# The mLSTM's decay rows of a hybrid encoder trunk: turned from a stride-0 column instead of multiplied out of a scaled identity

## The chip, the cores and the metric

The kernel runs on one core of one Trainium2 chip. The metric is the device time of one execution in microseconds (us). The engines are named as the profile names them: PE is TensorE, PEld its weight loads, DVE is VectorE, ACT is ScalarE, POOL is GpSimd, SP is the queue that issues most DMAs. All matrices are float32. The large projections are done as three fp32r products of rounded parts, high by high, high by low and low by high.

## The reference

Two layers of an encoder over 256 tokens of width 1024. Each layer normalises its input, makes one wide projection for four token mixers (a gated DeltaNet "a", a neighbourhood attention "b", a grouped-query attention "c" and an mLSTM "d"), gates and projects each mixer's output, merges the four and adds one output projection to the residual. What matters here is the mLSTM, both directions, four heads, chunks of 64 tokens:

```python
bcum = jnp.cumsum(lf.reshape(B, H, N, C), axis=-1)
...
def step(carry, inp):
    c_st, n_st, m_st = carry
    q_n, k_n, v_n, ig_n, b_n = inp
    d_log = jnp.where(causal, b_n[..., :, None] - b_n[..., None, :] + ig_n[..., None, :], -jnp.inf)
    m_inter = b_n + m_st[..., None]
    m = jnp.maximum(jnp.max(d_log, axis=-1), m_inter)
    s = jnp.einsum('bhid,bhjd->bhij', q_n, k_n) * jnp.exp(d_log - m[..., None])
    ...
```

Apart from terms that are constant along a row, `d_log` at (i, j) is the column index's number `ig_j - b_j`, masked. The kernel holds `av = ig - b` as a column (a token on each partition, one value for each head) and needs it as rows: every partition must have all 128 values of `av` along its free dimension.

## The kernel before

Tokens lie on the 128 partitions, as two tiles of two chunks. A step s (0 to 3) pairs one chunk of the forward with one of the backward scan, so that all four heads of both directions are done in one 128-partition tile. For each engine the order of its work within a layer is written out by hand as a string of step names, in the table `ORDER` (lines 124 to 209); both layers use the same strings. Synchronisation is by semaphores written by hand; each engine runs its list strictly in order, so a step that waits holds everything behind it on that engine.

The projections run through a weight stream: SP loads a 128x512 block of weights into a ring of six (L694), ACT rounds it to its high part (`split`, L1271), DVE subtracts to get the low part (`split`, L1563), and PE multiplies (L764 to L766). A ring slot is loaded again once its split is done, a place for parts is rounded again once PE has used it. So the stream follows PE. PE's list interleaves these products with the small products of the mixers.

The steps that the change and the prediction speak of:

- `d_rows(s)` makes the decay rows of step s. POOL multiplies the identity by `av` of each head, which gives four 128x128 diagonal matrices side by side in `prob` (128x512, tile "mid" of the profile; L2128). PE multiplies them by a matrix of ones (a constant in "tab"; L1128), so that every partition of the bank `mb[s % 2]` gets the diagonal as a row. DVE then adds the mask, takes a maximum by half and a maximum by row (L1910 to L1912). POOL does `d_rows.0` and `d_rows.1` early, among its steps of the DeltaNet; `d_rows.2` and `d_rows.3` reuse `prob`, so they wait until PE has used steps 0 and 1. PE does `d_rows.0` and `.1` each between two pieces of projection, and `.2` and `.3` in a row.
- `d_max` (DVE, L1915 to L1931) runs a maximum over the steps, and `b_score` (PE L1082 and L1086, DVE L1885 and L1887, ACT L1486) is the score of the neighbourhood attention, next on DVE's list.
- `t1(s, n)`, `update(s, n)` (POOL L2058, PE L948, ACT L1276, then PE L959 and L964, DVE L1715) are rounds of the DeltaNet's triangular inverse; `kd(s)` (POOL L2081) scales its keys; `scan_v`, `scan_o` (PE L1002 to L1029, DVE L1735 and L1726) are its scan.
- `turn4` (L758) turns four 128x128 blocks by PE's transpose with the identity, which the kernel uses in many places.

Of the kernel before, what the change touches and what calls it, by code (L numbers as in the profile page):

```python
# [9 lines left out]
ALU = mybir.AluOpType  # L10
# [3 lines left out]
P = 128  # L14
# [48 lines left out]
def constants():  # L63

    i = np.arange(P)
    same = (i[:, None] // C) == (i[None, :] // C)
    lo = (i[:, None] < C) & same
    hi = (i[:, None] >= C) & same
    le, ge = i[:, None] <= i[None, :], i[:, None] >= i[None, :]

    before = [(lo & le) | (hi & ge), (lo & ge) | (hi & le)]
    eye = np.eye(P, dtype=bool)
    out = {"ident": eye, "ones": np.ones((P, P))}
    for k in range(2):
        out[f"cum{k}"] = before[k]
        out[f"after{k}"] = before[1 - k] & ~eye
        out[f"mask{k}"] = np.where(before[1 - k], 0.0, -BIG)
    out["half0"] = np.repeat(i[:, None] < C, P, axis=1)
    out["half1"] = np.repeat(i[:, None] >= C, P, axis=1)
    out["same"] = same  # L80
    fold = lambda a: np.concatenate([a[0:C, 0:C], a[C:P, C:P]])
    out["eyes"] = fold(eye)
    for k in range(2):
        out[f"half_mask{k}"] = fold(out[f"mask{k}"])
    for n in range(LEVELS):
        for k in (1, 0):
            b = (i % C) >> n
            down = (b[:, None] % 2 == 1) & (b[None, :] == b[:, None] - 1)
            level = (lo & down) | (hi & down.T) if k == 0 else (lo & down.T) | (hi & down)
            out[f"level{k}_{n}"] = fold(level)  # L90
    tokens = np.stack([np.concatenate([np.arange(C) + C * c for c in CHUNKS[t]]) for t in range(NT)])
    m = HD // 4
    inv = (np.float32(10000.0) ** (-np.arange(m, dtype=np.float32) / np.float32(m))).astype(np.float32)
    row = (tokens // GRID).astype(np.float32)[..., None] * inv
    col = (tokens % GRID).astype(np.float32)[..., None] * inv
    cos = np.concatenate([np.cos(row), np.cos(row), np.cos(col), np.cos(col)], -1)
    sin = np.concatenate([-np.sin(row), np.sin(row), -np.sin(col), np.sin(col)], -1)
    out["cos"] = cos.transpose(1, 0, 2).reshape(P, NT * HD)
    out["sin"] = sin.transpose(1, 0, 2).reshape(P, NT * HD)
    c = np.arange(GRID)  # L100
    c0 = np.clip(c - WIN // 2, 0, GRID - WIN)
    win = (c[None, :] >= c0[:, None]) & (c[None, :] < c0[:, None] + WIN)
    out["window"] = np.tile(np.where(win, 0.0, -BIG), (2, 1))

    return {k: np.asarray(v, np.float32) for k, v in out.items()}


def const_layout():
    at, where = 0, {}
    for name, a in constants().items():  # L110
# [82 lines left out]
        scale.0  # L193
    """, """
        scale.1 rope cols a_norm diagonal.0 diagonal.1 diagonal.2 rows.0 rows.1 t1.0.1 c_prep t1.1.1 t1.0.2 t1.1.2 t1.0.3 t1.1.3 t1.0.4 t1.1.4 t1.0.5
        diagonal.3 rows.2 t1.1.5 rows.3 uw.0 qd.0 kd.0 uw.1 qd.1 t1.2.1 scan_o.0 t1.3.1 d_rows.0 t1.2.2 d_rows.1 kd.1 t1.3.2 t1.2.3 t1.3.3 uw.2 qd.2
        t1.2.4 t1.3.4 scan_o.1 t1.2.5 t1.3.5 d_prep kd.2 uw.3 qd.3 b_prep scan_o.2 a_sum scan_o.3 d_rows.2 d_rows.3 d_m d_scan.0 add:branch:2,0@0
        d_step.0 add:branch:2,0@1 d_step.1 d_step.2 d_step.3 d_scan.1 add:branch:2,1@0 d_scan.2 add:branch:2,1@1 add:branch:1,0@0 d_scan.3
        add:branch:1,0@1 d_sum add:branch:1,1@0 add:branch:1,1@1 add:branch:3,0@0 add:branch:3,0@1
    """, """  # L200
# [75 lines left out]
def build(nc, x_in, norm_g, w_in, conv_a, dn_a_log, dn_dt_bias, dn_norm_g, na_q_norm, na_k_norm, na_rpb,  # L276
          ga_q_norm, ga_k_norm, ml_i_bias, ml_f_bias, ml_norm_g, w_branch, w_out, table, out):
    ctx = ExitStack()
    with ctx:
# [278 lines left out]
        rms_y = sem("rms_y", 2)  # L558
        y_ready = sem("y_ready", 8)
        ones_ready = sem("ones_ready", 1)  # L560
        diag2_ready = sem("diag2_ready", 4)
        m_args = sem("m_args", 4)
        m_exp = sem("m_exp", 2)
        m_terms = sem("m_terms", 3)
# [33 lines left out]
        def products_done(kind, arg):  # L598

            return weights_used, unit_of(kind, arg, depth(kind) - 1) + 1  # L600
        ident, ones = K("ident"), K("ones")
        PARAMS = 10

        def xt_of(s):
# [116 lines left out]
        with nc.Block() as block:  # L721
# [24 lines left out]
            for layer in range(DEPTH):  # L746
# [5 lines left out]
                def _(pe):  # L752
# [370 lines left out]

                    def d_rows(s):
                        j = s % 2
                        pe.wait_ge(*at(diag2_ready, s + 1))
                        pe.wait_ge(*room(mb[j], ("a", s)))
                        mm(mb[j].t[:, :], ones, prob[:, j].rearrange("p g n -> p (g n)"), start=True, stop=True).then_inc(mb[j].full, 1)  # L1128

                    def d_turn(s):  # L1130
                        j = s % 2
# [872 lines left out]
                def _(pool):  # L2004
# [113 lines left out]
                        pool.wait_ge(*released(("pj", "d", 0, 0)))  # L2118
                        pool.memset(vaug[:, :, :, HD:HD + 1], 1.0).then_inc(ones_ready, 1)

                    def d_rows(s):
                        j = s % 2
                        if s == 0:
                            pool.wait_ge(*released(("y", "c", 1)))
                        if s >= 2:
                            pool.wait_ge(*filled(("a", s - 2)))
                        dg = prob[:, j].rearrange("p g n -> p (g n)")
                        pool.tensor_tensor(heads(dg, H), over(ident, H), along(av[:, s], P), ALU.mult).then_inc(diag2_ready, 1)  # L2128

                    def d_m():  # L2130
                        pool.wait_ge(*at(m_exp, 2))
                        pool.wait_ge(*at(ones_ready, 1))
# [25 lines left out]
                    def scale(t, of=layer):  # L2158
# [5 lines left out]

                    run("POOL", scale=scale, next_scale=lambda t: scale(t, layer + 1), rope=make_rope, cols=cols, diagonal=diagonal, a_norm=a_norm, rows=rows,
                        t1=t1, uw=uw, qd=qd, kd=k_decayed, scan_o=scan_o, a_sum=lambda: sum_rms("a"), d_sum=lambda: sum_rms("d"), c_prep=c_prep, b_prep=b_prep,
                        d_prep=d_prep, d_rows=d_rows, d_m=d_m, d_step=d_step, d_scan=d_scan, add=add)


# [17 lines left out]
```

## Time and profile before

| What | Value |
|---|---|
| Median of 3 runs | 962.58 us (962.46 to 967.27) |
| The profiled execution's own time | 968.08 us |
| Its span | 966.0 us |
| PE busy | 903.6 us (94%) |
| DVE busy | 660.0 us (68%) |
| ACT busy | 496.8 us (51%) |
| POOL busy | 208.6 us (22%) |
| Granted PE clock, mean | 0.988 |

The profile is of one execution. Its time is 5.5 us above the median and near the highest of the three runs; 2.1 us of it lie outside the span. Times in the rows below are microseconds from the start of the span. Layer 0 runs from about 27 to 495 us, layer 1 from there to the end. A PE record's duration includes the depth of the pipeline: what an instruction costs the stream is the distance from its start to that of the next instructions, not its own duration.

### The profile page before, as it was taken

How to read it: one execution, taken by the hardware profiler on the slowest of the kernel's cores; microseconds unless marked ns; L12 is line 12 of the kernel's file. 1: busy time of each engine (PE TensorE's matmuls, PEld its weight loads, DVE VectorE, ACT ScalarE, POOL GpSimd, SP SyncE). 2: the span in 40 equal slices, each digit the busy share in tenths (PEclk: the TensorE clock that was granted, in tenths of full speed). 3: DMA queues.
4: the chain of work that ended last, by engine and by line, in shares of the span. 5: the costliest groups of instructions: out<-in, count | busy, mean ns of one | idle time of the engine just before them, and what ended most of it. 6: DMA issues, size and time to landing. Idle time of an engine off the chain costs nothing.

```text
span 966.0 us, 18557 instructions
## 1 busy us (share of the span) xinstructions
PE 903.6 (94%) x7206; PEld 745.9 (77%) x7206; DVE 660.0 (68%) x1205; ACT 496.8 (51%) x997; POOL 208.6 (22%) x220
## 2 busy tenths in 40 slices
PE   0899989999999999999999999899999999999998
PEld 0798868787778788877879887687777777887786
DVE  0579895656437888568766989655644777875874
ACT  1546753554445466535545666344543555655452
POOL 0201521135240100322120122213334010032310
PEclk9999999999999999999989999899999999999999
DMA  7473544434339535548657346343333693443764
GB/s 214 128 231 114 179 136 130 116 91 127 118 92 215 142 98 174 143 132 213 201 153 227 101 161 208 91 131 89 88 111 110 164 208 99 142 144 100 216 196 109
DMA packets 101964, 141.03 MB, mean 146 GB/s; under 512 B 31102, under 2 KB 45558, under 8 KB 101750
## 3 DMA queue, kind: packets, MB, share of 16 engines
q1 hardware_dynamic: 97995, 138.76, 49.7%
q10 hardware_dynamic: 3883, 1.10, 0.6%
q8 instruction: 58, 0.95, 0.4%
q14 instruction: 28, 0.23, 0.1%
HBM read 136.67 MB, written 7.27 MB: 149 GB/s over the span
## 4 chain that ended last, share of the span: by engine, by line
PE 72%; DVE 15%; ACT 3%; DMA 3%; ACTq 2%; POOL 2%; issue 2%; SPq 1%; POOLq 0%; DVEq 0%
PE pj L764 14%; PE pj L766 13%; PE pj L765 13%; DVE w_low L1563 5%; PE pair L758 4%; PE mb L764 4%; PE mb L766 3%; PE mb L765 3%; DMA ring<-in_w_in 2%; DVE big L1632 2%; PE pair L964 2%; ACTq L719 2%; PE mb L1104 1%; PE pair L959 1%; PE mb L758 1%
## 5 line engine op out<-in xcount | busy, mean ns | idle before, releaser
L1563 DVE TENSOR_TENSOR w_low<-ring,w_high 128x512 fp32r<-128x512 f32 x460 | 324.4, 747 | 85.1 <-ACT w_high L1271 84.0
L1271 ACT ACTIVATE w_high<-ring 128x512 fp32r<-128x512 f32 x460 | 277.2, 629 | 189.0 <-PE pj L766 120.9
L764 PE MATMUL pj<-w_high,h_high 128*128 128x512 f32 x584 | 238.4, 408 | 4.9 <-DVE w_low L1563 4.9
L766 PE MATMUL pj<-w_high,h_low 128*128 128x512 f32 x584 | 228.4, 391 | 0.0
L765 PE MATMUL pj<-w_low,h_high 128*128 128x512 f32 x584 | 228.2, 391 | 0.0
L764 PEld LDWEIGHTS pj<-w_high,h_high 128*128 128x128 f32 x584 | 110.0, 188 | 33.0 <-DVE w_low L1563 7.0
L766 PEld LDWEIGHTS pj<-w_high,h_low 128*128 128x128 f32 x584 | 109.8, 188 | 24.1
L765 PEld LDWEIGHTS pj<-w_low,h_high 128*128 128x128 f32 x584 | 110.3, 189 | 21.0 <-issue 0.5
L1276 ACT ACTIVATE big<-pair 128x512 f32<-128x512 f32 (+2 forms) x136 | 61.1, 481 | 78.7 <-PE pair L948 47.1
L2058 POOL TENSOR_TENSOR big<-big,tab 128x256 f32<-128x256 f32 x40 | 35.4, 894 | 127.8 <-PE pair L948 70.3
L2156 POOL TENSOR_TENSOR zbuf<-zbuf,mid 128x512 f32<-128x512 f32 x20 | 30.5, 1532 | 102.8 <-DVE mid L1977 102.8
L1715 DVE TENSOR_TENSOR big<-big,pair 128x512 f32<-128x512 f32 x32 | 21.3, 682 | 39.6 <-PE pair L964 39.6
L764 PE MATMUL mb<-w_high,h_high 128*128 128x512 f32 x112 | 45.3, 405 | 0.0
L766 PE MATMUL mb<-w_high,h_low 128*128 128x512 f32 x112 | 43.7, 390 | 0.0
L765 PE MATMUL mb<-w_low,h_high 128*128 128x512 f32 x112 | 43.6, 389 | 0.0
L758 PE MATMUL pair<-tab,mid 128*128 128x128 f32 x80 | 14.2, 325 | 30.1 <-DVE mid L1572 30.1
L765 PE MATMUL pj<-h_low,w_high 128*128 128x256 f32 x128 | 36.2, 283 | 0.0
L766 PE MATMUL pj<-h_high,w_low 128*128 128x256 f32 x128 | 36.2, 283 | 0.0
L764 PE MATMUL pj<-h_high,w_high 128*128 128x256 f32 x128 | 36.2, 283 | 0.0
L758 PEld LDWEIGHTS pair<-tab,mid 128*128 128x128 f32 x80 | 10.5, 164 | 33.2 <-issue 28.1
L764 PE MATMUL pj<-w_high,y_high 128*128 128x512 f32 x88 | 35.7, 405 | 0.0
L766 PE MATMUL pj<-w_high,y_low 128*128 128x512 f32 x88 | 34.4, 391 | 0.0
(291 smaller groups left out, 1621.5 us busy)
## 6 DMA issues: line engine op xcount, KB each, us to landing
ring<-in_w_in SPq DMA_DIRECT2D x368, 256.0 KB, 3.4
ring<-in_w_branch SPq DMA_DIRECT2D x64, 256.0 KB, 3.3
ring<-in_w_out SPq DMA_DIRECT2D x32, 256.0 KB, 3.3
big<-skew SPq DMA_DIRECT2D x32, 128.0 KB, 4.9
skew<-lines SPq DMA_DIRECT2D x16, 224.0 KB
out_x<-btm SPq DMA_DIRECT2D x8, 256.0 KB, 3.9
btm<-out_x SPq DMA_DIRECT2D x8, 256.0 KB, 5.6
tab<-in_table SPq DMA_DIRECT2D x1, 1408.0 KB, 12.3
```

The costliest lines, as they stand in the source:

```text
L719: queue.dma_start(dst, src[None, :].to_broadcast([P, src.shape[0]])).then_inc(params_in, 16)
L758: last = tr(bank.t[0:width, k * P:(k + 1) * P], v, ident)
L764: mm(o, r32(a), r32(b), start=start, stop=False, skip_group_check=True)
L765: mm(o, r32(a), r32(b_low), start=False, stop=False, skip_group_check=True)
L766: return mm(o, r32(a_low), r32(b), start=False, stop=stop, skip_group_check=True)
L964: last = mm(b.t[rows_of(r), c:c + C], sT1[rows_of(r), j, h], xt_of(s)[rows_of(r), h], start=True, stop=True)
L1271: f(r32(part(u, 0)), ring[:, u % RAW], ACT.Copy).then_inc(w_rounded, 1)
L1276: f(dst, view(bank_of(key).t), ACT.Copy, scale=scale).then_inc(bank_of(key).free, 1)
L1563: tt(r32(part(u, 1)), ring[:, u % RAW], part(u, 0), ALU.subtract).then_inc(w_split, 1)
L1715: tt(v, v, b.t[:, lo:lo + 2 * H * C], ALU.subtract).then_inc(b.free, 1)
L2058: pool.tensor_tensor(sLm[:, j].rearrange("p (k h) n -> p k h n", k=2), sLT[:, j].rearrange("p (k h) n -> p k h n", k=2), both, ALU.mult)\
L2156: pool.tensor_tensor(m, m, gact[i % 2][:, t], ALU.add).then_inc(merge_done, 1)
```

## The change

The POOL step `d_rows` and its four entries in POOL's list are gone, with its semaphore and the constant of ones (the constants' table is 128 columns narrower, 64 KB of its 1408 KB load). PE's `d_rows(s)` stands where it stood, but turns, for each head, `av`'s column, read with stride 0 as a 128x128 matrix whose columns are all the same, so that each row of the result is the column itself. It waits for `av` instead of for POOL.

```diff
-    out = {"ident": eye, "ones": np.ones((P, P))}
+    out = {"ident": eye}
...
                     def d_rows(s):
                         j = s % 2
-                        pe.wait_ge(*at(diag2_ready, s + 1))
+                        pe.wait_ge(*at(terms_ready, 3))
                         pe.wait_ge(*room(mb[j], ("a", s)))
-                        mm(mb[j].t[:, :], ones, prob[:, j].rearrange("p g n -> p (g n)"), start=True, stop=True).then_inc(mb[j].full, 1)
+                        turn4(mb[j], [along(av[:, s], P)[:, h] for h in range(H)])
...
-                    def d_rows(s):
-                        j = s % 2
-                        if s == 0:
-                            pool.wait_ge(*released(("y", "c", 1)))
-                        if s >= 2:
-                            pool.wait_ge(*filled(("a", s - 2)))
-                        dg = prob[:, j].rearrange("p g n -> p (g n)")
-                        pool.tensor_tensor(heads(dg, H), over(ident, H), along(av[:, s], P), ALU.mult).then_inc(diag2_ready, 1)
```

POOL's list, in the DeltaNet of layer 0, from `t1.2.1` and `t1.3.1` (L2058 x2) over `d_rows.0`, `t1.2.2`, `d_rows.1` and `kd.1` to `t1.3.2` and `t1.2.3`. Before:

```order
35 L2075 TENSOR_TENSOR big<-big,small 128x512
36 L2058 TENSOR_TENSOR big<-big,tab 128x256 x2
37 L2128 TENSOR_TENSOR mid<-tab,small 128x512
38 L2058 TENSOR_TENSOR big<-big,tab 128x256
39 L2128 TENSOR_TENSOR mid<-tab,small 128x512
40 L2081 TENSOR_TENSOR big<-big,small 128x512
41 L2058 TENSOR_TENSOR big<-big,tab 128x256 x3
```

And after (lines of the file are one or more lower there: L2058 is L2057, L2081 is L2080):

```order
35 L2074 TENSOR_TENSOR big<-big,small 128x512
36 L2057 TENSOR_TENSOR big<-big,tab 128x256 x3
37 L2080 TENSOR_TENSOR big<-big,small 128x512
38 L2057 TENSOR_TENSOR big<-big,tab 128x256 x3
39 L2067 TENSOR_TENSOR big<-big,small 128x512
```

The two identity products are gone, and `t1.2.2` and `kd.1` follow `t1.3.1` at once.

PE's list at `d_rows.2` and `d_rows.3` of layer 0, between a piece of the projection `branch:0,0` and one of `gate:2,0`. Before:

```order
1224 L765 MATMUL mb<-w_low,y_high 128x512
1225 L766 MATMUL mb<-w_high,y_low 128x512
1226 L1128 MATMUL pair<-mid,tab 128x512 x2
1227 L764 MATMUL pj<-w_high,h_high 128x512
1228 L765 MATMUL pj<-w_low,h_high 128x512
```

And after:

```order
1224 L764 MATMUL mb<-w_low,y_high 128x512
1225 L765 MATMUL mb<-w_high,y_low 128x512
1226 L757 MATMUL pair<-tab,small 128x128 x8
1227 L763 MATMUL pj<-w_high,h_high 128x512
1228 L764 MATMUL pj<-w_low,h_high 128x512
```

Two products of 512 columns became eight turns of 128 columns, in the same place; nothing else on PE moved.

## Rows read from the trace of the kernel before

**Rows 1.** The page, part 1: busy time, share, instructions of PE.

```profile
PE 903.6 (94%) x7206; PEld 745.9 (77%) x7206; DVE 660.0 (68%) x1205; ACT 496.8 (51%) x997; POOL 208.6 (22%) x220
```

**Rows 2.** PE by line, L1128 (ns min/median/max, first and last start).

```profile
L1128 PEld LDWEIGHTS pair<-mid,tab x16: 187/188/189, 316.2 to 797.2; 128*128 128x128 f32 x16
L1128 PE MATMUL pair<-mid,tab x16: 590/591/592, 316.4 to 797.7; 128*128 128x512 f32 x16
```

**Rows 3.** Timeline of PE at d_rows.0, layer 0 (start us, us, ...).

```profile
316.40 1.02 PE L1128 MATMUL pair<-mid,tab 128*128 128x512 f32 x2
...
317.50 0.40 PE L765 MATMUL mb<-w_low,h_high 128*128 128x512 f32 x1
```

**Rows 4.** Timeline of PE at a turn4 between projections, layer 0.

```profile
442.38 0.60 PE L758 MATMUL mb<-tab,big 128*128 128x128 f32 x4
...
443.05 0.40 PE L765 MATMUL pj<-w_low,y_high 128*128 128x512 f32 x1
```

**Rows 5.** The chain of work that ended last, at a b_score of layer 0.

```profile
339.08 0.45 PE pair L1082 x2
```

**Rows 6.** Timeline of POOL, DeltaNet of layer 0.

```profile
224.34 1.04 POOL L2128 TENSOR_TENSOR mid<-tab,small 128x512 f32<-128x512 f32 x1
225.34 0.74 POOL L2058 TENSOR_TENSOR big<-big,tab 128x256 f32<-128x256 f32 x1
226.04 1.49 POOL L2128 TENSOR_TENSOR mid<-tab,small 128x512 f32<-128x512 f32 x1
227.49 1.49 POOL L2081 TENSOR_TENSOR big<-big,small 128x512 f32<-128x512 f32 x1
228.94 2.33 POOL L2058 TENSOR_TENSOR big<-big,tab 128x256 f32<-128x256 f32 x2
```

**Rows 7.** Timeline of DVE, the same stretch.

```profile
224.54 1.28 DVE L1735 COPY big<-mb 128x512 f32<-128x512 f32 x2
225.74 7.29 DVE L1563 TENSOR_TENSOR w_low<-ring,w_high 128x512 fp32r<-128x512 f32 x7
232.95 1.27 DVE L1715 TENSOR_TENSOR big<-big,pair 128x512 f32<-128x512 f32 x2
```

**Rows 8.** Timeline of DVE, layer 0, while POOL does nothing.

```profile
283.14 3.10 DVE L1563 TENSOR_TENSOR w_low<-ring,w_high 128x512 fp32r<-128x512 f32 x5
```

**Rows 9.** Timeline of PE, the stretch of rows 6 and 7.

```profile
226.76 0.69 PE L948 MATMUL pair<-big 64*64 64x64 f32 x32
...
227.72 0.39 PE L765 MATMUL pj<-w_low,h_high 128*128 128x512 f32 x1
...
231.95 1.09 PE L1002 MATMUL mb<-big 128*64 128x128 f32 x16
233.77 1.06 PE L948 MATMUL pair<-big 64*64 64x64 f32 x32 [0.72 <-DVE big L1715]
...
235.09 0.40 PE L765 MATMUL pj<-w_low,h_high 128*128 128x512 f32 x1
```

**Rows 10.** Timeline of PE, the same place in layer 1.

```profile
703.76 1.06 PE L948 MATMUL pair<-big 64*64 64x64 f32 x32 [0.72 <-DVE big L1715]
```

**Rows 11.** Timeline of DVE at the first b_score of layer 0.

```profile
336.17 0.69 DVE L1885 SCALAR_TENSOR_TENSOR mid<-pair,big 128x512 f32<-128x512 f32 x1 [0.52 <-PE pair L1086]
```

**Rows 12.** POOL by line, L2128.

```profile
L2128 POOL TENSOR_TENSOR mid<-tab,small x8: 1043/1270/1492, 224.3 to 791.1; 128x512 f32<-128x512 f32 x8
```

**Rows 13.** Timeline of PE, late in layer 0: its longest wait behind the turns.

```profile
436.77 0.50 PE L764 MATMUL pj<-w_high,h_high 128*128 128x512 f32 x1 [1.72 <-DVE w_low L1563]
```

**Rows 14.** Busy time by stretch: PE, PEld, DVE, ACT, POOL, granted clock, DMA share, GB/s.

```profile
310.00:316.00 6.00, 5.66 (x38) 4.86 (x37) 4.58 (x7) 4.56 (x9) 0.14 (x1) 1.00 0.84 193
...
495.00:507.00 12.00, 11.05 (x41) 8.71 (x40) 6.39 (x10) 3.58 (x8) 4.72 (x9) 0.72 0.30 87
```

More of the change, by code:

```diff
@@ L195 @@
         scale.1 rope cols a_norm diagonal.0 diagonal.1 diagonal.2 rows.0 rows.1 t1.0.1 c_prep t1.1.1 t1.0.2 t1.1.2 t1.0.3 t1.1.3 t1.0.4 t1.1.4 t1.0.5
-        diagonal.3 rows.2 t1.1.5 rows.3 uw.0 qd.0 kd.0 uw.1 qd.1 t1.2.1 scan_o.0 t1.3.1 d_rows.0 t1.2.2 d_rows.1 kd.1 t1.3.2 t1.2.3 t1.3.3 uw.2 qd.2
-        t1.2.4 t1.3.4 scan_o.1 t1.2.5 t1.3.5 d_prep kd.2 uw.3 qd.3 b_prep scan_o.2 a_sum scan_o.3 d_rows.2 d_rows.3 d_m d_scan.0 add:branch:2,0@0
+        diagonal.3 rows.2 t1.1.5 rows.3 uw.0 qd.0 kd.0 uw.1 qd.1 t1.2.1 scan_o.0 t1.3.1 t1.2.2 kd.1 t1.3.2 t1.2.3 t1.3.3 uw.2 qd.2
+        t1.2.4 t1.3.4 scan_o.1 t1.2.5 t1.3.5 d_prep kd.2 uw.3 qd.3 b_prep scan_o.2 a_sum scan_o.3 d_m d_scan.0 add:branch:2,0@0
         d_step.0 add:branch:2,0@1 d_step.1 d_step.2 d_step.3 d_scan.1 add:branch:2,1@0 d_scan.2 add:branch:2,1@1 add:branch:1,0@0 d_scan.3
@@ L560, in build @@
         ones_ready = sem("ones_ready", 1)
-        diag2_ready = sem("diag2_ready", 4)
         m_args = sem("m_args", 4)
@@ L600, in products_done @@
             return weights_used, unit_of(kind, arg, depth(kind) - 1) + 1
-        ident, ones = K("ident"), K("ones")
+        ident = K("ident")
         PARAMS = 10
@@ L2166, in _ @@
                         t1=t1, uw=uw, qd=qd, kd=k_decayed, scan_o=scan_o, a_sum=lambda: sum_rms("a"), d_sum=lambda: sum_rms("d"), c_prep=c_prep, b_prep=b_prep,
-                        d_prep=d_prep, d_rows=d_rows, d_m=d_m, d_step=d_step, d_scan=d_scan, add=add)
+                        d_prep=d_prep, d_m=d_m, d_step=d_step, d_scan=d_scan, add=add)
 _INS = ["x", "norm_g", "w_in", "conv_a", "dn_a_log", "dn_dt_bias", "dn_norm_g", "na_q_norm", "na_k_norm", "na_rpb",
```

## The prediction

> **What bounds the kernel now.** I read the page's busy times first: PE is busy 903.6 us of a span of 966.0, 94% [rows 1]. Then I went through PE's timeline for every wait of over 0.15 us. Between the DeltaNet and the end of a layer there are few, so almost everywhere an instruction taken off PE's stream is worth its length, and an instruction off another engine is worth something only where it feeds one of those few waits. So two questions decide: what does d_rows cost PE before and after, and does POOL's part of it feed a wait of PE?
>
> **The products on PE.** Before, one d_rows is a float32 product of 512 columns; the trace has it as two records, 16 in all for eight products [rows 2]. Records overlap, so I take distances between starts. From the start of L1128 to the start of the second following product (L765) are 317.50 - 316.40 = 1.10 us [rows 3]. After, it is a turn4. One stands between the same kind of products at 442.38, and there the same distance is 443.05 - 442.38 = 0.67 us, with four records, one for each turn [rows 4]. The difference is 0.43 us for each d_rows, eight in the kernel: **3.4 us**. PE has no wait in front of these products and they are fed early, so this lies on its stream in full. The new wait, for av, is over long before (DeltaNet steps that ran a hundred microseconds earlier waited for the same signal), so nothing queues behind it. The wait for room in the bank is the same as before and shows no idle time.
>
> The trace has no turn whose source is read with stride 0. The nearest row on PE is the mask product of b_score, whose moving operand repeats 64 columns eight times: two products of 512 columns take 0.45 us [rows 5], as much as two plain ones at 0.23. Repeating addresses costs nothing there, so I take zero for the lower and likeliest end. For the other end I double the pitch of a turn: 0.11 us on each of the 32, 3.5 us in all, which would eat this term. A gain from the repeat has no reason, since the stream already moves at the pitch of plain turns.
>
> The Trainium skill, "SBUF — State Buffer", section "Door 1: The DMA port swizzle", says that consecutive accesses within one 16-byte line run at full bandwidth; by it the stride-0 read costs nothing, and the sum stays as it is. No row here shows such a line's effect on PE's weight load.
>
> **POOL's identity products in the DeltaNet.** POOL has eight, of 1.04 to 1.49 us [rows 12]. POOL is not the bound, but look at what DVE does beside them. At 225.74 DVE starts seven splits that take until 232.95, 7.2 us [rows 7]; while POOL is idle a split follows the last by (3.10 - 0.69) / 4 = 0.60 us [rows 8], and seven take 4.2. The extra 3.0 us fall together with d_rows.1, kd.1 and two t1 of POOL, which run from 226.04 to 231.27, and the 512-element ones take 1.49 us there instead of 1.04 [rows 6]. So the two engines take turns when both read SBUF with two operands. Behind the splits on DVE stand the two updates L1715, and PE waits for them: 0.72 us before the 32 records at 233.77, which then take longer too. From their start to the next L765 pass 1.32 us, while the same group at 226.76 needs 0.96 [rows 9]. The stall is 0.72 + 0.36 = 1.08 us, and layer 1 has the same wait [rows 10].
>
> After the change POOL goes from t1.3.1 (ends 224.3) straight to t1.2.2 (0.70) and kd.1, 225.04 to 226.04, mostly beside DVE's copies out of PSUM, beside which d_rows.0 took only 1.04. That leaves some 0.3 us of kd.1 and twice 0.7 us for t1.3.2 and t1.2.3 in the way of the splits: 225.74 + 4.2 + 0.3 + 1.4 = 231.6 for the first L1715, 232.3 and 232.9 for the ends of the two. PE ends the scan's L1002 at 231.95 + 1.09 = 233.04, and uses the second update 0.3 us later still. Both are there, so the stall goes whole: 2 x 1.08 = **2.2 us**. What is late next there is PE's own L1002. The price could be less: if ACT's rounding holds the last split, up to nothing.
>
> By the Trainium skill, "SBUF — State Buffer", section "SBUF: two separate sides", whichever of a GpSimd operation and a VectorE operation with two SBUF inputs comes first holds the shared ports for its whole length and the other blocks. The rows agree with that, 1.49 against 1.04 us on POOL. By it d_rows.1 alone gives back 1.04 us to the splits, and the sum above is the same.
>
> **d_rows.2 and d_rows.3 on POOL** ran beside five splits at 319.66. DVE gets some 0.85 us back before the second d_rows. Nothing comes of it directly, since DVE's next meeting with PE is the first b_score, where it waited 0.52 us for PE [rows 11]. But it matters as cover: PE arrives there 4 x 0.43 = 1.7 us earlier, and DVE, freed of 0.85, is about 0.3 us late instead of 0.5 early. The turn of the probabilities behind it has about 0.9 us of slack, so I cost this at nothing; without the cover it would be 0.2 to 0.4 us a layer.
>
> **The smaller table** is 64 KB of a load that runs in the first 20 us; at most 0.3 us, taken as nothing.
>
> **The sum** is 3.4 + 2.2 = 5.6 us off the profiled execution's 968.08, so 962.5 for it. The median of the runs is 962.58, 5.5 lower than that execution; the same difference from the median gives **957.0 us**, 0.58% less. A measurement of this kernel tells about 0.5% from no change, 4.8 us, so the forecast lies only just beyond that, at 957.8.
>
> **The rivals.**
> 1. Only PE's term comes. The seven splits are held by something else (rounding by ACT, other POOL work shifting into them) and the stall stays. 962.6 - 3.4 = 959.1. For it: the splits have 1.4 us of POOL work in them still. Against: the slack of 0.4 to 0.7 us above.
> 2. Only the stall's term comes. PE's gain at the turns is taken up by a later wait, or a turn of this source is run as two records like a plain product. 962.6 - 2.2 = 960.4. For it: PE waits 1.72 us late in the layer [rows 13], behind a DVE that is full there. Against: that chain starts from a product of PE and moves with it, and the weight stream follows PE.
> 3. The stride-0 load costs double: 962.6 - 5.6 + 3.5 = 960.5.
> 4. Neither term arrives, the change doing nothing for the time: 962.6.
> 5. Slower: the turns lower the clock. Where PE has the lower of its levels a stretch of 12 us has 0.72 of the full clock, a loss of 12 x 0.28 = 3.4 us [rows 14]. If each of the three places of turns in a layer brought one such loss, six would cost 20 us against 5.6 won: 977. It decides from the second such loss on. Against it stands the granted clock of 1.00 from 310 to 316 us, where 24 turns follow each other [rows 14]; the new ones are four or eight in a row.
>
> The Trainium skill, "TensorE: Matmul & The Clock Gate", section "Part 4: PE-mode transpose", says that transposes do not count as busy for the clock in the way products do. That is rival 5's rule; the full clock beside 24 turns speaks against its mattering here.
>
> **How the numbers follow.** The forecast 0.64, of which three quarters (0.48) lie below 957.8; its own range is 955.5 to 958.5. Rival 1 gets 0.12, rivals 2 and 3 0.07 each, rival 4 0.05 and rival 5 0.05. Faster by over 0.5%: 0.48. Within it: 0.16 + 0.12 + 0.07 + 0.07 + 0.05 = 0.47. Slower: 0.05. The range of 954.6 to 962.2 takes in rivals 1 to 3 and leaves out 4, 5 and a small tail below, some 0.15.
>
> **What would show it.** In the changed kernel's profile a d_rows on PE should be four records, 0.67 us from its first start to the second next product; more says rival 3. The seven splits should take under 6 us, the wait of 0.72 before L948 should be gone and the 32 records should be followed by L765 after 0.96; if they are not, rival 1. PE's later waits should be the old ones, no longer; else rival 2. The granted clock should stay at 1.00 behind the turns. The prediction is wrong if PE's stream shows a new wait between 330 and 345 us, where I count on 0.9 us of slack.

## The result, and the profile after

| What | Before | After |
|---|---|---|
| Median, 20 runs of either | 965.13 us (962.46 to 968.82) | 961.12 us (956.88 to 966.36) |
| Ratio of after to before | | 0.9963, 95% interval [0.9947, 0.998] |
| The profiled execution's own time | 968.08 us | 956.88 us |
| Its span | 966.0 us | 954.9 us |
| Granted PE clock, mean | 0.988 | 0.994 |

The changed kernel is 4.0 us faster, 0.37%. The forecast was 957.0 us and 0.58%, so the size was wrong: too much gain in the sum, and a starting point from three runs (962.58) where the median of twenty is 965.13.

The page of the changed kernel, its span and its part 1:

```profile
span 954.9 us, 18581 instructions
PE 893.0 (94%) x7222; PEld 740.1 (78%) x7222; DVE 656.6 (69%) x1205; ACT 497.5 (52%) x997; POOL 193.3 (20%) x212
```

PE is 10.6 us less busy than in [rows 1], and the two spans differ by 11.1 us. That is far more than the medians differ by, so the first thing to read is how much of it is the change at all. Busy time by stretch of the kernel before, round the start of layer 1 and through its projections (busy us and instructions of PE, PEld, DVE, ACT and POOL, granted clock, DMA share, GB/s):

```profile
480.00:515.00 35.00, 32.60 (x152) 26.76 (x151) 21.00 (x33) 17.38 (x36) 6.53 (x12) 0.90 0.45 133
515.00:620.00 105.00, 97.14 (x798) 85.95 (x797) 90.17 (x207) 58.65 (x114) 20.96 (x22) 0.95 0.52 160
```

The same stretches of the changed kernel:

```profile
480.00:515.00 35.00, 32.60 (x176) 27.20 (x175) 23.34 (x36) 17.98 (x36) 7.02 (x12) 1.00 0.51 155
515.00:620.00 105.00, 99.08 (x886) 85.87 (x888) 94.01 (x214) 63.94 (x127) 20.32 (x24) 1.00 0.54 166
```

The last figures but two are the granted clock. By them the execution before lost at most 35 x 0.10 + 105 x 0.05 = 8.8 us to the clock there (an estimate: PE doesn't work all the time), the one after nothing. Between the same two instructions, the start of layer 1 (493.84 before, 493.17 after) and its first wait before L1029 (691.86 and 683.14), the changed kernel's PE takes 8.0 us less. Of these, 1.8 us are a shorter wait at one turn4 (2.65 us instead of 4.45), and whether that one comes from the clock isn't shown. From 20 to 160 us the clock is the other way round (0.98 before, 0.96 after), which PE's timeline shows as 0.4 us: the first wait before L1029 comes at 221.87 before and at 222.28 after. So most of the 11 us lie at places that the change doesn't touch. In a second execution of the changed kernel the clock of the second stretch is 0.95 again. The spans can't be compared as wholes, and I compare stretches of PE's timeline between the same two instructions instead.

PE's timeline of the changed kernel at the places that the prediction spoke of (start us, us, engine, line, operation, [wait before it <- what ended it]; lines are one lower than before):

```profile
233.33 0.69 PE L947 MATMUL pair<-big 64*64 64x64 f32 x32
...
234.29 0.40 PE L764 MATMUL pj<-w_low,h_high 128*128 128x512 f32 x1
...
315.61 0.60 PE L757 MATMUL pair<-tab,small 128*128 128x128 f32 x4
...
316.28 0.39 PE L764 MATMUL mb<-w_low,h_high 128*128 128x512 f32 x1
...
328.33 0.60 PE L757 MATMUL pair<-tab,mid 128*128 128x128 f32 x4
...
329.67 0.63 PE L757 MATMUL pair<-tab,mid 128*128 128x128 f32 x4 [0.74 <-DVE small L1910]
330.23 0.71 PE L1119 MATMUL pair<-big 64*128 64x128 f32 x8
331.77 0.71 PE L1119 MATMUL pair<-big 64*128 64x128 f32 x8 [0.83 <-ACT big L1275]
```

Three things stand here. The wait of 0.72 us before the 32 records is gone, and they are followed by the next product after 0.96 us instead of 1.32 [rows 9]. A d_rows is four turns and takes 316.28 - 315.61 = 0.67 us, the distance of [rows 4] to the hundredth, so the stride-0 read costs nothing. And at 329.67 there is a wait that the kernel before didn't have: 0.74 us in front of the second four turns of `d_prep`, for DVE's reduce L1910. Layer 1 has the same.

DVE's timeline of the changed kernel:

```profile
226.15 5.61 DVE L1562 TENSOR_TENSOR w_low<-ring,w_high 128x512 fp32r<-128x512 f32 x7
231.72 1.39 DVE L1714 TENSOR_TENSOR big<-big,pair 128x512 f32<-128x512 f32 x2
...
318.87 3.09 DVE L1562 TENSOR_TENSOR w_low<-ring,w_high 128x512 fp32r<-128x512 f32 x5
...
328.83 0.69 DVE L1910 TENSOR_REDUCE small<-pair 128x8 f32<-128x512 f32 x1
```

POOL's timeline of the changed kernel, in the stretch of [rows 6]:

```profile
224.07 1.43 POOL L2057 TENSOR_TENSOR big<-big,tab 128x256 f32<-128x256 f32 x2 [4.54 <-ACT big L1419]
225.45 1.05 POOL L2080 TENSOR_TENSOR big<-big,small 128x512 f32<-128x512 f32 x1
227.75 2.26 POOL L2057 TENSOR_TENSOR big<-big,tab 128x256 f32<-128x256 f32 x2 [1.25 <-PE pair L947]
```

The seven splits take 5.61 us instead of 7.29 [rows 7], and the five at 318.87 take 3.09, the pace of [rows 8]. In the kernel before they start at 319.66 and take 3.94, and POOL's timeline there is:

```profile
317.50 1.22 POOL L2128 TENSOR_TENSOR mid<-tab,small 128x512 f32<-128x512 f32 x1 [7.37 <-PE pair L1128]
321.13 1.32 POOL L2128 TENSOR_TENSOR mid<-tab,small 128x512 f32<-128x512 f32 x1 [2.40 <-PE pair L1128]
```

Only d_rows.3 runs beside the five splits; d_rows.2 has ended at 318.72, before the first of them. So the 0.85 us are those of one product.

Now the new wait. The second four turns of `d_prep` go into bank `mb[1]`, which holds the decay rows of step 3 until DVE's reduce has read them. In the kernel before, DVE's timeline has that reduce here:

```profile
330.47 0.69 DVE L1911 TENSOR_REDUCE small<-pair 128x8 f32<-128x512 f32 x1
```

and PE's timeline, in the same place, all eight turns without a gap and then a short wait for ACT:

```profile
330.87 1.07 PE L758 MATMUL pair<-tab,mid 128*128 128x128 f32 x8
332.15 0.71 PE L1120 MATMUL pair<-big 64*128 64x128 f32 x8 [0.21 <-ACT big L1276]
```

The reduce ended at 331.16, and the fifth turn was due about 331.3 (330.87 and four turns of 0.11). In the changed kernel the turn that waits starts 0.15 us behind the end of the reduce (328.83 + 0.69 = 329.52, and 329.67), so before, too, it couldn't have started ahead of 331.31. The bank came free just in time: no idle time, and no slack either. After the change PE is 4 x 0.43 = 1.72 us earlier there and DVE only 3.94 - 3.09 = 0.85, so PE is 0.87 us early, and 0.74 of that shows as the wait. The old wait of 0.21 us for ACT behind the turns is gone in return, so that some 0.6 us a layer are lost.

Three stretches of PE's timeline hold most of what the kernels differ in: S1 between two waits of the DeltaNet's scan (L1029, from 222 to 253 us), S2 from the turns at 311 us to the second group of masked products (L1120, 333.70 before, 331.77 after), S3 from there to the wait of [rows 13], all in us per layer. "Sum" is the two layers' S1, S2 and S3 against before. The last columns are ratios of medians.

| Kernel | S1 | S2 | Bank wait | S3 | Sum | Ratio | 95% interval |
|---|---|---|---|---|---|---|---|
| before | 31.02 | 21.84 | none | 103.07 | 0 | 1 | |
| after | 29.84 | 20.70 | 0.74 | 103.12 | -4.5 | 0.9963 | [0.9947, 0.998] |
| again | 29.84 | 20.71 | 0.74 | 103.11 | -4.5 | 0.9956 | [0.9939, 0.9972] |
| e1, turns only | 31.05 | 21.56 | 1.29 | 103.07 | -0.5 | 1.0008 | [0.9984, 1.0033] |
| e2, POOL later | 29.84 | 21.84 | none | 103.07 | -2.4 | 0.9983 | [0.9968, 0.9998] |
| e3, rows first | 29.84 | 20.09 | none | 103.07 | -5.9 | 0.9931 | [0.9913, 0.9949] |
| e12, e3 again | 29.85 | 20.10 | none | 103.07 | -5.8 | 0.9919 | [0.9903, 0.9935] |
| e6, memset | 30.00 | 20.72 | 0.69 | 103.09 | -4.2 | 0.9946 | [0.9916, 0.9975] |
| e8, turns twice | 29.84 | 22.01 | none | 103.08 | -2.0 | 0.9954 | [0.9934, 0.9974] |
| e7, turns, POOL later | 29.84 | 21.56, 21.96 | 1.29 | 104.58, 105.97 | +1.9 | 1.0013 | [0.9986, 1.004] |
| e9, e7 and rows first | 29.85 | 20.36 | 0.41, 0.35 | 103.14 | -5.2 | 0.9932 | [0.9909, 0.9956] |
| e10, bank 0.6 later | 29.84 | 21.45 | 1.50, 1.33 | 103.11, 104.58 | -1.6 | 0.9986 | [0.9964, 1.0008] |
| e11, products, bank 1.8 later | 31.02 | 23.73 | 2.05 | 104.61, 104.63 | +6.9 | 1.0036 | [1.0012, 1.0059] |

Of the changed kernel's 4.5 us, S1 gives 2 x 1.18 and S2 2 x 1.14, and S3 takes back 2 x 0.05. Of 966 us that is a ratio of 0.9953, inside both intervals. The 11 us between the two profiled executions are these 4.5 and the 8.0 of layer 1, less the 0.4 ahead of S1 and 1.2 that the changed kernel's profile is longer at the end of layer 0: 10.9 of 11.1.

Two places outside the three stretches differ as well. The end of layer 0, from the wait of [rows 13] to the next layer's first wait for DVE, takes 57.07 and 57.32 us in the two profiles of the kernel before and 57.11 in e11, which like it has both PE's products and POOL's in their old places, and 57.6 to 59.0 in all eleven others (58.28 and 57.76 in the changed kernel), at a clock of 1.00 in each. And e2, e7 and e9 are 0.16 us a layer longer between the DeltaNet and S2, where they have POOL's two moved products; the "sum" leaves that out.

### The profile page after: what moved, and what is told of

The parts are those of the page before. It is cut to its first block, busy times and chain, and to the rows that moved or that the text cites. A ratio compares the mean times of both kernels' runs of the same rounds, so it can differ in the third digit from the quotient of the medians.

```text
span 954.9 us, 18581 instructions
## 1 busy us (share of the span) xinstructions
PE 893.0 (94%) x7222; PEld 740.1 (78%) x7222; DVE 656.6 (69%) x1205; ACT 497.5 (52%) x997; POOL 193.3 (20%) x212
## 4 chain that ended last, share of the span: by engine, by line
PE 72%; DVE 15%; ACT 4%; DMA 2%; issue 2%; ACTq 2%; POOL 2%; SPq 1%; POOLq 0%; DVEq 0%
PE pj L763 15%; PE pj L765 14%; PE pj L764 13%; DVE w_low L1562 4%; PE pair L757 4%; PE mb L763 3%; PE mb L765 3%; PE mb L764 3%; PE pair L963 2%; DVE big L1631 2%; ACTq L718 2%; PE mb L1103 1%; DMA ring<-in_w_in 1%; PE pair L958 1%; ACT w_high L1270 1%
## 5 line engine op out<-in xcount | busy, mean ns | idle before, releaser
L1562 DVE TENSOR_TENSOR w_low<-ring,w_high 128x512 fp32r<-128x512 f32 x460 | 320.3, 736 | 82.8 <-ACT w_high L1270 81.6
L2057 POOL TENSOR_TENSOR big<-big,tab 128x256 f32<-128x256 f32 x40 | 35.3, 896 | 129.4 <-PE pair L947 71.6
L1714 DVE TENSOR_TENSOR big<-big,pair 128x512 f32<-128x512 f32 x32 | 21.5, 682 | 37.4 <-PE pair L963 37.3
```

The lines of the kernel that those rows point to most:

```text
L1562: tt(r32(part(u, 1)), ring[:, u % RAW], part(u, 0), ALU.subtract).then_inc(w_split, 1)
L1714: tt(v, v, b.t[:, lo:lo + 2 * H * C], ALU.subtract).then_inc(b.free, 1)
L2057: pool.tensor_tensor(sLm[:, j].rearrange("p (k h) n -> p k h n", k=2), sLT[:, j].rearrange("p (k h) n -> p k h n", k=2), both, ALU.mult)\
```

## The experiments

**The changed kernel and the kernel before, once more.**

> The changed kernel once more. Theory A (two gains, one given back in part): in each layer 1.1 us come from the stall behind VectorE's seven splits and 1.1 to 1.2 us from the shorter d_rows on TensorE, of whose 1.72 us some 0.6 go to a new wait of 0.74 us at the turns of d_prep, since the bank that they fill is freed by VectorE's d_rows.3. Both layers give 4.6 us, a ratio of 0.995. Theory B (a transfer takes part of it): the end of layer 0, where the ring waits for its weights, gives back another 1.2 us, as in the one profile so far; then the ratio is 0.9965 and the wait for weights there is longer here than in the kernel before, in every profile.

Measured: 961.55 us against 965.77. The wait is 0.74 us in both layers again.

> The kernel before once more, for its trace. Theory A: the same 31.01, 21.84 and 103.07 us in the three stretches of each layer, and in the last stretch of layer 0 (from the wait of 1.72 us to the turns of the merged rows) anything from 29.1 to 30.3 us, as it hangs on transfers. Theory B (the change lengthens that stretch by letting the weights be asked for at a worse time): 29.1 us again, where the changed kernels had 29.8 to 30.3.

Measured: 966.01 us against 966.14 of its other runs, ratio 1.0 [0.9979, 1.0022]; that is what no change looks like here. The end of layer 0 behind S3 holds waits of ACT for loads of `w_branch`. I had thought that it might take some of the gain. Its first part, to the turns of the merged rows, is 29.11 and 29.37 us before, 30.33 and 29.81 after, and 29.86 and 31.07 for the same edit e3. So it is some 0.8 us shorter in the kernel before than in the changed one on average, but two profiles of one kernel differ by up to 1.2. Whether it gives back up to about 1 us of the gain stays open; these figures lean that way.

**e1: the turns alone.** POOL keeps its identity products, which nothing reads.

```diff
-                        mm(mb[j].t[:, :], ones, prob[:, j].rearrange("p g n -> p (g n)"), start=True, stop=True).then_inc(mb[j].full, 1)
+                        turn4(mb[j], [along(av[:, s], P)[:, h] for h in range(H)])
```

> The kernel before with the turns on TensorE alone: GpSimd still makes its identity products and TensorE still waits for them, but turns the column instead. Theory A: the stall of 0.72 us before L948 stays in both layers, the seven splits take 7.3 us, the three places of d_rows cost 0.43 us less each product, and a wait appears at d_prep that gives back 0.6 us or more (VectorE has not even the relief beside the five splits, so up to 1.4). 1.0 to 2.3 us faster than before, ratio 0.998 to 0.999. Rival (all of the gain is TensorE's shorter products, the identity products cost nothing): 4 us or more faster, ratio 0.996.

Measured: ratio 1.0008 [0.9984, 1.0033], no gain where 1.0 to 2.3 us were expected. PE's timeline of e1, at the DeltaNet's stall and at `d_prep`:

```profile
234.66 1.06 PE L948 MATMUL pair<-big 64*64 64x64 f32 x32 [0.72 <-DVE big L1715]
...
332.18 0.63 PE L758 MATMUL pair<-tab,mid 128*128 128x128 f32 x4 [1.29 <-DVE small L1911]
```

The stall of the DeltaNet is untouched. PE's 1.72 us a layer are there and nearly all lost again: S2 is shorter by 0.28 only, and 1.29 us stand as the wait for the bank. Without POOL's relief DVE isn't 0.85 us earlier, so PE runs into it by that much more: the first four turns, too, start 0.28 us late, right behind the reduce of d_rows.2 (330.12), and the second four the rest. Nearly nothing of the larger term of the sum comes without the part that the prediction costed at nothing.

**e2: POOL's products moved, nothing else.** POOL does d_rows.0 and .1 behind the DeltaNet's rounds; PE keeps its products.

```diff
-... scan_o.0 t1.3.1 d_rows.0 t1.2.2 d_rows.1 kd.1 t1.3.2 ... b_prep scan_o.2 a_sum scan_o.3 d_rows.2
+... scan_o.0 t1.3.1 t1.2.2 kd.1 t1.3.2 ... b_prep scan_o.2 d_rows.0 d_rows.1 a_sum scan_o.3 d_rows.2
```

> The kernel before with GpSimd's d_rows.0 and d_rows.1 moved out of the DeltaNet's rounds to behind scan_o.2, where GpSimd is idle and VectorE has slack; TensorE's ones products stay. Theory A: the seven splits take 5.6 us instead of 7.3, the stall before L948 is gone in both layers, 2.2 us faster than before, ratio 0.9977; nothing changes from 316 to 345 us. Rival (all of the gain is TensorE's): no gain, the stall stays or moves.

Measured: ratio 0.9983 [0.9968, 0.9998]. DVE's timeline of e2:

```profile
227.64 5.60 DVE L1563 TENSOR_TENSOR w_low<-ring,w_high 128x512 fp32r<-128x512 f32 x7
```

PE's timeline of e2, where the 0.72 us stood:

```profile
234.82 0.69 PE L948 MATMUL pair<-big 64*64 64x64 f32 x32
```

S1 is 29.84, as in the changed kernel, and S2 is that of before. So the stall's term is POOL's two early products and nothing else: 1.18 us a layer. Their new place isn't free: the five splits of [rows 8] take 3.94 us beside them instead of 3.10, and PE's stream is 0.16 us longer there, which leaves some 2.1 us, a ratio of 0.9979.

**e3: the changed kernel with DVE's decay rows ahead of two splits**, to bring the bank free earlier.

```diff
-        ... take:branch:0,0@0 split+2 d_rows.2 d_rows.3 split+1 d_max
+        ... take:branch:0,0@0 d_rows.2 d_rows.3 split+3 d_max
```

> The changed kernel with VectorE's d_rows.2 and d_rows.3 put ahead of the two splits that stood in front of them. Theory A: the bank of d_rows.3 comes free 1.0 to 1.2 us earlier, the wait of 0.74 us at d_prep's turns goes (0.21 us of the old wait for ScalarE may come back), 0.5 to 0.7 us a layer, 1.0 to 1.4 us faster than the changed kernel: ratio to the kernel before 0.9935 to 0.994. Rival (the wait at d_prep is for something else, or the gain is taken up behind it): the same time as the changed kernel.

Measured: 959.63 us, ratio 0.9931 [0.9913, 0.9949]; it beats both kernels. DVE's timeline of e3, the reduce that frees the bank:

```profile
327.01 0.69 DVE L1910 TENSOR_REDUCE small<-pair 128x8 f32<-128x512 f32 x1
```

PE's timeline of e3 at `d_prep`:

```profile
327.36 1.11 PE L757 MATMUL pair<-tab,mid 128*128 128x128 f32 x8
328.64 0.72 PE L1119 MATMUL pair<-big 64*128 64x128 f32 x8 [0.17 <-ACT big L1275]
```

All eight turns run in one go again, and S2 is 21.84 - 20.09 = 1.75 us shorter than before: the whole of 4 x 0.43. This settles the cause. The missing 0.6 us a layer of the changed kernel were the bank, and the bank hung on the place of two splits in DVE's list.

A second time, on another chip:

> The changed kernel with DVE's d_rows.2 and d_rows.3 ahead of the two splits, once more. If the loss at the turns of d_prep (0.74 us of wait a layer in the changed kernel) is all that the order change takes back, the ratio to the kernel before is 0.9952 - 2 x 0.61 / 966 = 0.994, against 0.996 of the changed kernel; seen once at 0.9931. If that value was luck, 0.996.

Measured: 959.84 us against 967.05, ratio 0.9919 [0.9903, 0.9935]. That is below the 0.994 that the stretches give; 1 to 2 us of e3's gain are not in S1 to S3, and I haven't found them. The granted clock of the executions, 0.993 (e3) and 0.989 (e12) in the median against 0.989 and 0.988 of the kernel before, is higher by enough for some of it, which doesn't show that it is the cause.

**e6: e1 with POOL's product replaced by a write.** POOL writes zeros into the tile that nobody reads, in the same places of its list.

```diff
-                        pool.tensor_tensor(heads(dg, H), over(ident, H), along(av[:, s], P), ALU.mult).then_inc(diag2_ready, 1)
+                        pool.memset(dg, 0.0).then_inc(diag2_ready, 1)
```

> The kernel before with turns on TensorE, and on GpSimd, at the places of its four identity products, a memset of the same 128x512 tile, which reads nothing (the tile is no longer used by TensorE, so the result is the same). Theory A (shared reading ports): a memset takes no turn with VectorE's splits, so the seven splits take 5.6 to 6.2 us, the stall of 0.72 us before L948 is gone, and the wait at d_prep is 0.74 us as in the changed kernel, not 1.29: some 4 us faster than before, ratio 0.995 to 0.997. Rival (what counts is that GpSimd is occupied, so that its later steps come late): the stall stays and the kernel is like the one with turns alone, ratio 0.999 to 1.001.

Measured: ratio 0.9946 [0.9916, 0.9975], and no stall in the DeltaNet. POOL's timeline of e6:

```profile
227.76 0.54 POOL L2128 MEMSET mid<- 128x512 f32 x1
228.25 1.34 POOL L2081 TENSOR_TENSOR big<-big,small 128x512 f32<-128x512 f32 x1
```

DVE's timeline of e6:

```profile
228.01 6.24 DVE L1563 TENSOR_TENSOR w_low<-ring,w_high 128x512 fp32r<-128x512 f32 x7
```

The splits take 1.05 us less than beside the products [rows 7], which is the length of one product that nobody holds up (1.04, [rows 6]). What is left above 5.61 is kd.1, which the two writes push into the splits: it starts 0.24 us behind the first of them here, and 0.70 ahead of it in the changed kernel. But the write itself lies beside the splits for 0.3 us only. The five splits of the decay rows are the cleaner place. DVE's timeline of e6 there:

```profile
320.89 3.09 DVE L1563 TENSOR_TENSOR w_low<-ring,w_high 128x512 fp32r<-128x512 f32 x5
```

And POOL's:

```profile
321.53 0.53 POOL L2128 MEMSET mid<- 128x512 f32 x1 [2.65 <-PE pair L758]
```

The write lies wholly inside the splits, and they take 3.09 us, as in the changed kernel, where POOL does nothing. A product in the same place cost them 0.85. So it is not POOL at work that holds DVE, but POOL reading. The Trainium skill, "SBUF — State Buffer", section "Who interferes with whom", says that a VectorE instruction with two SBUF inputs contends with a GpSimd instruction that reads SBUF and not with one that only writes it; the trace agrees (3.09 us beside the write, 3.94 beside the product).

**e8: e3 with every turn of the decay rows done twice**, to measure the disputed cost by itself where nothing waits.

```diff
+                        for h in range(H):
+                            tr(mb[j].t[:, h * P:(h + 1) * P], along(av[:, s], P)[:, h], ident)
                         turn4(mb[j], [along(av[:, s], P)[:, h] for h in range(H)])
```

> The changed kernel with VectorE's d_rows.2 and d_rows.3 first (the fastest so far), and each d_rows turned twice into the same bank, so eight turns for four. Theory A: a turn of the stride-0 column costs TensorE 0.11 us and its stream is worth its whole length here: 0.44 us for each of eight d_rows, 1.75 us a layer, 3.5 us slower than that kernel (959.6), so 963 and a ratio of 0.997; the stretch from 310 to 330 us is 21.8 us instead of 20.09. Rival (slack beside it): less than 2 us slower.

Measured: ratio 0.9954 [0.9934, 0.9974]. PE's timeline of e8 at d_rows.0:

```profile
316.61 0.60 PE L1128 MATMUL pair<-tab,small 128*128 128x128 f32 x4
317.04 0.60 PE L757 MATMUL pair<-tab,small 128*128 128x128 f32 x4
...
317.71 0.39 PE L764 MATMUL mb<-w_low,h_high 128*128 128x512 f32 x1
```

Four turns more cost 0.43 us, 0.11 each. S2 grows by 22.01 - 20.09 = 1.92 us for 16 of them, 0.12 each. A plain turn costs that too, so rival 3 is out, and on a free stretch PE's time is worth its length. The medians show less of it: 961.27 us is 1.6 above e3, where theory A said 3.5 and its rival under 2; by the ratios e8 is 2.2 us above e3 and 3.4 above e12. Its executions had a granted clock of 0.993 in the median against 0.989 of the kernel before, so the medians alone don't decide between the two; S2 does, in both layers (21.95 and 22.08).

**e7: e1 and e2 together**, the changed kernel with POOL's dead products kept, d_rows.0 and .1 of them out of the splits' way.

> Turns on TensorE, GpSimd's d_rows.0 and d_rows.1 kept but moved behind scan_o.2, d_rows.2 and d_rows.3 kept in place. Theory A: from the scan at 222 us to that at 252 us 29.84 us as in the changed kernel (the kernel before 31.01), but from 312 to 334 us 21.56 us as with turns alone (the changed kernel 20.70), since the two identity products beside VectorE's splits delay its d_rows and the wait at d_prep is 1.29 us. Per layer 1.17 + 0.28 = 1.45 us, 2.9 us faster than before, ratio 0.997. Rival (the products at 317 and 321 us cost nothing, as the prediction had it): 20.7 us from 312 to 334 and 4.6 us faster, ratio 0.995.

Measured: ratio 1.0013 [0.9986, 1.004]. By S1 and S2 it had to be 2.9 us faster than before; it isn't. PE's timeline of e7 from `d_prep` on:

```profile
329.78 0.63 PE L758 MATMUL pair<-tab,mid 128*128 128x128 f32 x4 [1.29 <-DVE small L1911]
...
331.89 1.03 PE L1120 MATMUL pair<-big 64*128 64x128 f32 x8 [0.83 <-ACT big L1276]
332.85 1.22 PE L1082 MATMUL pair<-window_r,eye_r 128*128 128x512 f32 x2
...
335.81 0.50 PE L764 MATMUL pj<-w_high,h_high 128*128 128x512 f32 x1
```

Busy time by stretch of e7, the same place, one microsecond each (the granted clock is the last figure but two):

```profile
331.00:332.00 1.00, 0.17 (x4) 0.14 (x3) 0.83 (x6) 0.70 (x3) 0.00 (x0) 1.00 0.14 33
332.00:333.00 1.00, 1.00 (x9) 0.78 (x9) 0.83 (x7) 0.11 (x1) 0.00 (x0) 0.57 0.82 246
...
335.00:336.00 1.00, 1.00 (x7) 0.54 (x4) 0.09 (x1) 0.00 (x0) 0.00 (x0) 0.73 0.00 0
336.00:337.00 1.00, 1.00 (x5) 0.84 (x5) 0.97 (x2) 0.00 (x0) 0.00 (x0) 1.00 0.00 0
```

The clock falls to the lower level (1.2 of 2.4 GHz) at 332.1 us, behind the waits of 1.29 and 0.83 us, and is back at full at 335.5. The record of L1082 takes 1.22 us where it takes 0.73 at full clock. Layer 1 has the same fall, longer: from 799.8, within the second wait, to 806.6. Together they cost S3 1.5 + 2.9 = 4.4 us, and S2 of layer 1 another 0.4; 4.2 us is what the median lacks. The ten executions of e7 had a granted clock of 0.984 in the median, the kernel before 0.989, so the profiled one isn't a single case. So a kernel whose every engine does less work than before, or the same, came out no faster.

e7 left two readings: the clock fell because of the longer wait, or for a cause of its own. Three runs on one chip tell them apart.

**e9: e7 with e3's order**, which takes the bank wait away and leaves POOL's products.

```diff
-        ... take:branch:0,0@0 split+2 d_rows.2 d_rows.3 split+1 d_max
+        ... take:branch:0,0@0 d_rows.2 d_rows.3 split+3 d_max
```

> The kernel with PE's turns and with POOL's identity products kept but moved behind the DeltaNet's rounds, and on top of it DVE's d_rows.2 and d_rows.3 ahead of the two splits, so that the bank comes free earlier. In the kernel without that last step the granted clock stood at 0.50 from about 332.6 to 335.3 us and again at 799.7 to 807, right behind a wait of 1.29 us for the bank at the turns of d_prep and one of 0.83 us behind the masked products. Clock theory (it is the wait between the turns that brings the clock down): with the wait of 1.29 us gone or under 0.4 us the clock is 1.00 at both places, the stretch behind takes 103.1 us in both layers instead of 104.6 and 106.0, and the median falls from 967.4 to 960 to 961 (4.2 for the clock, 2 x 1.2 for the waits). Rival (the clock fell there by chance or for another cause than the wait): only the waits are saved, 967.4 - 2.4 = 965, and low clock shows at the two places again.

Measured: ratio 0.9932 [0.9909, 0.9956], against 1.0013 of e7. PE's timeline of e9:

```profile
330.31 0.63 PE L758 MATMUL pair<-tab,mid 128*128 128x128 f32 x4 [0.41 <-DVE small L1911]
...
332.42 0.72 PE L1120 MATMUL pair<-big 64*128 64x128 f32 x8 [0.83 <-ACT big L1276]
```

The wait fell by 0.9 us, the clock is 1.00 at both places, and S3 is 103.14 in both layers. The median moved by 0.0081 of 966, 7.8 us, where the waits alone are worth 2 x 1.2 and the two profiles differ by 7.1 in S1 to S3. On its chip the kernel before had a median of 968.14, so I compare ratios and not medians.

**e10: the changed kernel with the bank held 0.6 us longer.** DVE does the reduce that frees it twice.

```diff
+                        for _ in range(1 if s == 3 else 0):
+                            link(reduce(amx[:, s], b.t.rearrange("p (h k n) -> p h k n", h=H, k=2), X, ALU.max))
                         reduce(amx[:, s], b.t.rearrange("p (h k n) -> p h k n", h=H, k=2), X, ALU.max).then_inc(b.free, 1)
```

> The changed kernel with the bank of d_rows.3 held 0.6 us longer: DVE does the reduce that frees it twice. POOL does nothing here. Clock theory: the wait at the turns of d_prep grows from 0.74 to some 1.35 us, and in a good part of the executions the granted clock falls to 0.50 behind it for 3 to 7 us, which costs 1.5 to 3 us a layer: median 961.5 + 1.2 + up to 4.4 = 963.5 to 967, with slow clock in some executions. Rival (the wait costs only itself): 962.7, clock 1.00 from 325 to 345 us in every layer.

Measured: ratio 0.9986 [0.9964, 1.0008]. PE's timeline of e10, layer 1:

```profile
799.85 0.63 PE L757 MATMUL pair<-tab,mid 128*128 128x128 f32 x4 [1.33 <-DVE small L1912]
...
801.96 0.72 PE L1119 MATMUL pair<-big 64*128 64x128 f32 x8 [0.83 <-ACT big L1275]
802.60 1.22 PE L1081 MATMUL pair<-window_r,eye_r 128*128 128x512 f32 x2
```

In layer 1 the clock fell behind it (L1081 again 1.22 us, S3 1.5 us longer). In layer 0, with a wait of 1.50 us, it didn't. Against the changed kernel the ratio is 0.0023 to 0.0030 higher, 2.2 to 2.9 us, where the wait alone is worth 2 x 0.74 = 1.5.

**e11: the kernel before with the bank held 1.8 us longer**, the reduce done four times. PE makes the rows by products here, as before.

```diff
+                        for _ in range(3 if s == 3 else 0):
+                            link(reduce(amx[:, s], b.t.rearrange("p (h k n) -> p h k n", h=H, k=2), X, ALU.max))
                         reduce(amx[:, s], b.t.rearrange("p (h k n) -> p h k n", h=H, k=2), X, ALU.max).then_inc(b.free, 1)
```

> The kernel before, with its products on PE, and the bank of d_rows.3 held 1.8 us longer: DVE does the reduce that frees it four times. PE's wait at the turns of d_prep becomes 1.6 to 1.9 us, longer than in the kernels with turns. If the wait alone brings the clock down, low clock shows behind it here too and the median goes from 965.9 to 965.9 + 3.2 + 4 = 973. If turns in place of products are needed for it (turns count less as work for the clock than products), the clock stays at 1.00 and the median is 965.9 + 2 x (1.6 to 1.8) = 969.

Measured: ratio 1.0036 [1.0012, 1.0059]. PE's timeline of e11:

```profile
333.69 0.63 PE L758 MATMUL pair<-tab,mid 128*128 128x128 f32 x4 [2.05 <-DVE small L1913]
...
335.80 1.02 PE L1120 MATMUL pair<-big 64*128 64x128 f32 x8 [0.83 <-ACT big L1276]
336.75 1.22 PE L1082 MATMUL pair<-window_r,eye_r 128*128 128x512 f32 x2
```

The clock fell here too, in both layers, without a single turn in the decay rows. So the change's turns are not needed for it. Whether they make it likelier at the same length isn't told, since this wait is the longer one. The two falls of this profile and the waits would add 6.9 us. The median has 3.5 [1.2, 5.7], about what the waits alone are worth (2 x 1.9 = 3.8), and close to the 3.1 expected for a clock that stays up. The twelve executions have a granted clock of 0.988 in the median, as the kernel before, and the profiled one 0.984. So the profile shows the falls and the median doesn't; it looks as if they don't come in every execution.

Over all profiles, before the masked products at `d_prep`: with a bank wait of 1.29 us or more the clock fell in 5 of 8 layers (e1 neither, e7 both, e10 one, e11 both), with 0.74 or less in none of 20. The Trainium skill, "TensorE: Matmul & The Clock Gate", section "Part 1: The HAM clock gate (the "warmup" mystery)", says that the clock follows how busy TensorE has just been, and that the moment at which this is looked at isn't tied to the kernel; e1 and e7, with the same two waits and a different clock, agree with that.

## Why the prediction was wrong

**What bounds the kernel.** Right: S1 and S2 show PE's stream as the bound, and in e3 and e8 they give and take PE's time at its length.

**The products on PE, 3.4 us.** The price was right (0.67 us against 1.10, and 1.75 us a layer where nothing takes it back). The step that failed is the sentence "The wait for room in the bank is the same as before and shows no idle time". It read the absence of idle time as slack. The bank of d_rows.3 came free at 331.16 us and was wanted about 331.3; 1.72 us earlier on PE against 0.85 on DVE turns that into a wait of 0.74. This term brought 2 x 1.14 = 2.3 us instead of 3.4.

**DVE's relief, costed at nothing.** The same error seen from DVE. The prediction looked for the next meeting of DVE and PE at the first score of the neighbourhood attention, and priced the missing cover at 0.2 to 0.4 us a layer. The next meeting was the bank, 5 us earlier, and the cover was worth (21.56 - 20.70) = 0.86 us a layer (e1 against after). The prediction named "a new wait between 330 and 345 us" as what would prove it wrong, and that wait came, at 329.67, before the place for which the slack of 0.9 us had been worked out. It also read d_rows.2 and d_rows.3 as running beside the five splits; only d_rows.3 does (321.13 to 322.45), and the 0.85 us are its alone.

**The stall of the DeltaNet, 2.2 us.** Right in its mechanism and its place, and near in its size: 2 x 1.18 = 2.4 us, by e2 alone and by the changed kernel. The splits ended a little earlier than worked out: the first L1714 starts at 231.72 in an execution that is 0.41 us later by then, so at 231.3 against 231.6.

**The stride-0 read.** Right: 0.67 us to the hundredth.

**From profile to median.** The sum was 5.6 us and the stretches have 4.5: the bank takes 1.2 and S3 0.1, and the stall gave 0.2 more than its 2.2. The medians have 4.0, with an interval from 1.9 to 5.1. The rest of the miss in the number itself, 957.0 against 961.12, is 2.55 us of baseline: three runs gave 962.58, twenty 965.13. The three were 962.58, 967.27 and 962.46, two of them near the low end of the twenty. The ratio was the sounder forecast: 0.9942 against 0.9963.

**The rivals.** Rival 1 fell with the changed kernel's S1 and with e2. Rival 3 fell with e8. Rival 4 is excluded by the interval. Rival 2 had the right shape, PE's gain taken up by a later wait, and the wrong place, the 1.72 us wait of [rows 13], which stands at 1.72 us in every kernel; it also took all of PE's gain, where a third went. Rival 5 did not come in the changed kernel, whose clock is 1.00 from 326 to 342 and from 790 to 810 us in both of its profiles. But its loss is real 0.6 us away: e9, e10 and e11 tie it to the wait that the turns open, and not to the turns themselves, as the prediction had it.

## What to carry to other kernels

When one engine is made faster, look at every bank and buffer that it gets from another engine behind the edit, and work out by how much each was in time before; no idle time there means only that the slack isn't negative. Relief on an engine that is not the bound is not worth nothing: it may be the half of the change that lets the other half through, and an order of two steps in its list (e3) brought 1.4 us more in these stretches, a third of what the change brought. And a wait of a microsecond among small products can cost more than itself: behind e7's 1.29 us the clock took 1.5 and 2.9 us. Read the granted clock behind every new wait.

## What the runs showed of the hardware that I had not expected

- The granted clock fell to half behind a wait of 1.29 us, some 1.3 us of small products and, in one layer, a second wait of 0.83 us; it stayed low for 3.4 us there and nearly 7 in the other layer (e7). In e1, with the same two waits, it didn't, nor in the changed kernel, with 0.74 and 0.83.
- A write of 128x512 on POOL (0.53 us) inside five of DVE's splits cost them nothing (3.09 us, e6); a product of the same size cost them 0.85 us (3.94 us, the kernel before).
- Two profiles of two kernels differed by 11 us where the kernels differ by 4. The start of layer 1 and its projections, the same code in both, made 8.0 us of it, at a clock of 0.90 and 0.95 in the one and 1.00 in the other.
